# A hybrid decoder layer on eight cores: two more weight slots, and a smaller reserved scratch

## The diff under test

The reserved scratch shrinks from 16 KB of each partition to 1 KB, and `RING` goes from 7 to 9, which takes 16 KB for two more raw slots. All buffers keep their sizes: the raw slots begin 15 KB lower, and what lies behind them ends up 1 KB higher. The slots that join late keep their conditions and get numbers that are two higher (7 to 17 become 9 to 19), so there are 9 slots from the first tile on and 20 at the end. `place_raw` is not edited, but it deals the tiles out anew.

```diff
-RING = 7
+RING = 9
@@
-    nc = bacc.Bacc("TRN2", target_bir_lowering=False, num_devices=CORES)
+    nc = bacc.Bacc("TRN2", target_bir_lowering=False, num_devices=CORES, dynamic_dma_scratch_size=1024)
```

## What the kernel has to compute

```python
h = rmsnorm(x, norm_pre_mix)
p = h @ w_in                                   # 1024 x 8192
xa, ga, q, fz, vi, og, gate_a, gate_b = split(p)
ya = rg_lru(causal_dwconv(xa), ...) * gelu(ga)        # a scan over tokens, per channel
yb = norm(hgrn2(q, fz, vi, ...)) * silu(og)           # 8 heads of gated linear attention
mix = sigmoid(gate_a) * (ya @ w_branch_a) + sigmoid(gate_b) * (yb @ w_branch_b)
x = x + rmsnorm(mix @ w_out, norm_post_mix)
h2 = rmsnorm(x, norm_pre_ffn)
u_gate, u_val = split(causal_dwconv(h2 @ w_up))       # 1024 x 5632
x = x + rmsnorm((gelu(u_gate) * u_val) @ w_down, norm_post_ffn)   # 2816 x 1024
```

## The kernel as it stood

| | us |
|---|---|
| median of 3 runs (364.02 to 385.54) | 364.65 |
| the profiled execution | 364.28 |
| its span on the slowest core, core 0 | 362.5 |
| spans of the 8 cores | 360.8 to 362.5 |
| TensorE busy on core 0 | 353.0 |

### One profiled run, no edit

The page is one execution under the profiler, slowest core; times in us unless marked ns, Lnnn a source line. Parts: engine busy times, 40 slices in busy tenths (PEclk is TensorE's granted clock), DMA queues, the critical chain, the costliest instruction groups (busy, mean ns, idle before and its releaser), DMA issues.

```text
span 362.5 us, 6894 instructions; the slowest of 8 cores (360.8 to 362.5 us)
## 1 busy us (share of the span) xinstructions
PE 353.0 (97%) x2869; PEld 215.9 (60%) x2869; DVE 178.4 (49%) x372; ACT 144.7 (40%) x248; POOL 43.3 (12%) x79
## 2 busy tenths in 40 slices
PE   6999999999999999999999999999999999999993
PEld 3778466486785888885685867754443544336330
DVE  2865805226777375146347485764431255433601
ACT  3654601156475641373454543744011432322301
POOL 1001004006050320014032050310000000000000
PEclk9999999999999999999999999999999999999999
DMA  7999879394635533055594709799999999999981
GB/s 207 321 341 370 273 230 312 114 313 134 233 116 183 166 111 122 0 138 165 181 306 155 237 21 320 246 290 317 279 322 349 328 348 331 338 349 334 338 297 33
DMA packets 14056, 86.72 MB, mean 239 GB/s; under 512 B 1719, under 2 KB 2759, under 8 KB 4040
## 3 DMA queue, kind: packets, MB, share of 16 engines
q1 hardware_dynamic: 13474, 86.00, 72.6%
q10 hardware_dynamic: 550, 0.27, 0.3%
HBM read 85.73 MB, written 0.26 MB: 237 GB/s over the span
## 4 chain that ended last, share of the span: by engine, by line
PE 83%; DMA 13%; ACT 1%; DVE 1%; SPq 1%; issue 0%; ACTq 0%
PE bank L1254 23%; DMA w_raw<-weights_dram 13%; PE bank L1264 12%; PE bank L1346 9%; PE bank L1350 8%; PE bank L1347 8%; PE bank L1243 4%; PE bank L1238 4%; PE bank L1239 4%; PE bank L1419 2%; PE bank L1409 2%; PE bank L1396 1%; PE bank L1398 1%; PE bank L1397 1%; PE bank L1358 1%; DVE w_lo L867 1%
## 5 line engine op out<-in xcount | busy, mean ns | idle before, releaser
L1346 PE MATMUL bank<-h_hi,w_hi 128*128 128x512 f32 x128 | 52.0, 407 | 0.0
L1347 PE MATMUL bank<-h_lo,w_hi 128*128 128x512 f32 x128 | 50.3, 393 | 0.0
L1254 PE MATMUL bank<-w_raw,g_f 128*32 128x512 f32 x320 | 36.3, 594 | 0.0
L1254 PE MATMUL bank<-w_raw,h_own 128*32 128x512 f32 x320 | 35.8, 594 | 0.0
L867 DVE TENSOR_TENSOR w_lo<-w_raw,w_hi 128x2048 fp32r<-128x2048 f32 x12 | 27.4, 2286 | 12.5 <-ACT w_hi L589 12.5
L1350 PE MATMUL bank<-h_hi,w_lo 128*128 128x512 f32 x128 | 32.4, 395 | 0.0
L562 POOL TENSOR_TENSOR k_t<-k_t,f_t 128x445 f32<-128x445 f32 x8 | 8.2, 1024 | 163.4 <-DVE f_t L977 163.4
L1346 PEld LDWEIGHTS bank<-h_hi,w_hi 128*128 128x128 f32 x128 | 24.1, 188 | 6.1 <-issue 0.4
L1350 PEld LDWEIGHTS bank<-h_hi,w_lo 128*128 128x128 f32 x128 | 24.1, 188 | 5.7
L1347 PEld LDWEIGHTS bank<-h_lo,w_hi 128*128 128x128 f32 x128 | 24.1, 188 | 4.9
L1238 PE MATMUL bank<-w_hi,h_hi 128*128 128x512 f32 x64 | 26.1, 408 | 0.3 <-ACT w_hi L589 0.3
(11 more groups left out here) (219 smaller groups left out, 547.9 us busy)
## 6 DMA issues: line engine op xcount, KB each, us to landing
w_raw<-weights_dram SPq DMA_DIRECT2D x77, 1024.0 KB, 15.3
x_in<-x_dram SPq DMA_DIRECT2D x4, 512.0 KB, 11.0
lru_w<-lru_w_dram SPq DMA_DIRECT2D x1, 1024.0 KB, 21.3
v_own<-v_tm ACTq DMA_DIRECT2D x2, 132.0 KB
valid<-there_dram SPq DMA_DIRECT2D x1, 256.0 KB, 21.3
x_own<-x_dram SPq DMA_DIRECT2D x2, 128.0 KB, 13.6
g_post<-gains_dram SPq DMA_DIRECT2D x2, 128.0 KB, 11.0
g_pref<-gains_dram SPq DMA_DIRECT2D x2, 128.0 KB, 9.3
```

The costliest lines, as they stand in the source:

```text
L1254: ins = MM(acc[Q * q:Q * q + Q, :], x[:, k0 + k, t:t + Q], w_raw[RAW_SLOT[tiles[q // 2]]][:, HALF * k:HALF * k + HALF], start=first and k ...
L1346: MM(psum, part_of(w_hi, k), h_hi[:, k, :], start=k == 0, stop=False)
L1347: MM(psum, part_of(w_hi, k), h_lo[:, k, :], start=False, stop=False)
```

## Expected

TensorE was taken to bound the kernel, with waits for weights only before the last two tiles; removing them wins 0.7 us on the slowest core, so 364.65 us becomes 363.9 us, range 363.1 to 365.4.

## On the chip

About level: a run takes 0.2% less time than it did.

The changed kernel takes 363.76 us (median of 21 runs), the kernel before 364.59 us (also 21): a ratio of 0.998, with a 95% interval of 0.9971 to 0.9989. The medians differ by 0.83 us; by the ratio it is 0.7 us. That is well inside the 2% that counts as no change, and the interval does not reach 1. In some executions of either kernel a die gets a lower clock and the time is some 20 us longer; the medians count those, the ratios leave them out.

What follows compares the result with a forecast made beforehand.

Steps and rivals of the forecast that it cites:

- What bounds the kernel: TensorE, busy 353.0 of core 0's 362.5 us, waits for weights only at the end, ahead of down9 and down10.
- The scratch and the addresses at nothing: Shrinking the scratch and moving the buffers' addresses costs nothing; the bound is 0 on both sides.
- Nothing from the early slots: At the start P1 and ga0a no longer wait for a slot, but nobody waits for them: worth 0.
- The shift of up2a by 3.7 us: Last stage: with two tiles fewer queued ahead, up2a lands 3.7 us sooner, and so does down10, at 351.0 on core 0.
- the term that I took for the landing behind it: Issue to landing of a tile that meets an idle queue, taken from out0b: 6.8 us, against up2a's 10.5.
- my upper bound of 6.2: Most that up2a could land sooner: two tiles at 3.12 us each, if nothing is lost to an idle queue.
- The sum: Each core's last 72 matmuls shrink to 15.67 us; slowest becomes core 7 at 361.8 us, so 0.7 us is won.
- The rate of the transfers: Rule speaking against the change: at 358 GB/s, not the measured 336, the tiles arrive in time and the change is worth nothing.
- The held-up start: Rival: P1 and ga0a, issued without their wait, push v0b back at the start; 364.7 to 370.2 us, chance 0.05.
- Nothing is won: Rival: the last core lost its time elsewhere, or small transfers alone hold up2a; 364.5 to 365.0 us, chance 0.22.
- a use of the scratch: Rival: SyncE's transfers draw on the scratch, 1 KB is short and the last stage starves; 0.03 with anything else slower.

Runs made afterwards that it cites:

- run with the late slots: Kernel before with 1 KB scratch and two more slots that place_raw gets only from P6 on; ratio 0.9969, median 363.86 us.
- run with one slot: Kernel before with one more slot (RING 8 in place of 7) and 9 KB of scratch; ratio 0.997.
- run with the other order: Kernel before, 7 slots and default scratch, with up2a and up3a issued ahead of the 18 small transfers; ratio 1.009.
- the hold: Changed kernel, with SyncE waiting for v0a to land before issuing the input's third and fourth quarter and all behind; ratio 0.9945, 364.29 us.

## Afterwards

### Why the prediction was right

**What bounds the kernel: right.** The waits ahead of `down9` and `down10` were what this change could win. Each lead that covers them gives the same ratio within its interval (one slot, two, two late ones), a lead of one tile less costs about a tile, and the waits go too without a slot more when the gap in the queue goes.

**The scratch and the addresses at nothing: right**, by the run with the scratch alone, within 0.2%, with the waits still there.

**Nothing from the early slots: right.** The run with the late slots has all of the gain.

**The shift of up2a by 3.7 us: right in kind, not in size.** On core 0, for which I had put it, `up2a` landed 5.6 us sooner and `down10` 6.3 us sooner (348.4, where I had put 351.0). The queue did run low, as I had put it, but the term that I took for the landing behind it, 6.8 us, came to 5.6, and the issue came 0.67 us sooner, 0.4 of it by the earlier `v0b` of this core (14.46 and 14.87). The shift came near my upper bound of 6.2. On core 1 the landing took the 6.8 us that I had taken, but `up2a` was issued 1.1 us later than on that core before, so it landed 1.5 us sooner; that its `down10` landed at 351.1, near my 351.0, is chance. The result did not hang on the size, as the run with one slot shows.

**The sum: right in size, and wrong in which core is last.** I had core 7 at 361.8 us; it was core 1 at 362.1 in the profiled execution, 363.8 us of time for 363.6 put. The cores don't keep their landing of `v0b` from run to run (core 1: 14.82 before and 15.60 after), so taking the gain core by core and then the slowest gives the size but not the name. Part of that is luck: on core 1 the later `v0b` took back 0.8 us, more than the 0.72 it had waited. I had put 0.7 us; by the ratio it is 0.7, by the medians 0.83.

**The rate of the transfers.** The transfers ran at 325 GB/s from 264 to 300 us on core 1 of the changed kernel and at 336 in the same stretch of core 0 before, and the kernel with 6 slots waits for four tiles in a row on core 4. The Trainium skill ("SBUF — State Buffer", "Summary: rules for kernel authors") says to reckon with about 358 GB/s. By it core 4 would have made up 28 x (3.12 - 2.93) = 5.3 us, an estimate, and hardly waited for the 5.0 us that it did. The measurement decides: with eight cores fetching, the stretches from 264 to 300 and from 300 to 340 us ran at 324 to 347 GB/s on every core of the kernels before and after. A short stretch can be faster, as the 384 GB/s over 6 us in the run with the other order show.

**The rivals.** The held-up start did not happen: `v0b` landed at 14.74 us in the mean before, 14.89 after, 14.99 with only seven slots dealt at the start. "Nothing is won" fell by the interval. No run shows a use of the scratch. What I did not foresee was outside the change: I put at most 0.5 us on the small transfers when I moved them behind two tiles, and core 5 lost 6.7 us by it, a part of them to the lower clock after TensorE's wait.

### What to carry to other kernels

When an engine waits for transfers only at the very end, look for the last gap in the queue that feeds it, not at the end: the lead it eats was fixed there. Then count how much lead is missing; memory beyond that (the second slot here) buys nothing. And since the time is that of the slowest core, work the gain out for each core from its own trace: core 0 had waited for 1.2 us, and the time fell by 0.7.

### What the runs showed of the hardware

A wait of TensorE can cost more than its length: in the run with the other order, 4 us of waiting were followed by 8 us at a mean clock of 0.65, 2.8 us more. The waits of 0.3 to 0.7 us at the end of the kernel before have only a few matmuls behind them, and the mean clock of each core of the kernels before and after is 0.995 or more.

`v0b`, second among the tiles, takes 12.43 us from issue to landing with the input's second half issued right behind it, and 12.94 us (another core, another chip) with that issued only at 10 us. The fairer comparison is the mean landing on one chip, 15.4 us with the hold and 15.5 without. What stood behind this transfer in the same queue did not measurably hold it up. A core's landing of it differed by up to 1.6 us between the cores of one execution (about 14.0 to 15.60 with the change), and that is the spread of the cores' spans there, 360.5 to 362.1.

Issues took longer with more transfers ahead of them: four small transfers of `g_pref` took 2.29 us to issue in the kernel before, on core 0, and 5.43 us with two more tiles ahead, on core 5 of the run with the other order (another chip):

```profile
253.13 2.29 SPq L500 DMA_DIRECT2D g_pref<-gains_dram  x4
...
255.62 5.43 SPq L500 DMA_DIRECT2D g_pref<-gains_dram  x4
```
